# Sequence compression with three half-width products per pair of chunks in place of four

## What was changed

For sequences 1 to 7 the chunks of a page are split into even ones e and odd ones o. Block 2c is A e(c) + B o(c), and block 2c+1 is A o(c) + B e(c+1). Both contain (A+B) o(c), which is computed once ("both"); "even" adds A (e(c) - o(c)) and "odd" adds B (e(c+1) - o(c)). Each of the three products has 8 matmuls on 128 columns, for keys and for values. VectorE computes A+B once (wab), and the differences of sequence s+2 at the end of sequence s, the even ones in place in the page buffer, the odd ones in a new tile (step). ScalarE copies the result of "both" out of PSUM, and VectorE adds it to the other two results, which it reads from PSUM, straight into the tile of hidden units. Sequence 0 keeps its four products; its sums are written in the new order of columns, by three additions per kind in place of one. The host lays the pages out with even and odd chunks apart. The kernel's ring buffer 3 holds step, and rank has a tile of its own.

```diff
         cab0 = ring[3][:, 0:1024].rearrange("p (k h c) -> p k h c", k=2, h=2)
-        rank = view(ring[3][:, 0:NSLC // 2 * NSLC], NSLC // 2, NSLC)
-        cab = a.take(2, 2, 2 * P)
+        step = view(ring[3], NPAGE, 16, 8)
+        rank = a.take(NSLC // 2, NSLC)
+        msum = a.take(2, P)
         osb = a.take(3, P)
         grt = a.take(36)
-        assert a.lo <= prompt_end
+        wab = [a.take(8, P), view(sbuf[:, TOTAL - 1024:TOTAL], 8, P)]
...
-            def compress(s, quarters):
-                if 0 in quarters:
+            def compress(s, kind, products):
+                if (kind, products[0]) == (0, "both"):
                     pe.wait_ge(in_cmp[s % 2], 16 * NPAGE * (s // 2 + 1))
+                    pe.wait_ge(wab_ready, 1)
+                    pe.wait_ge(kvc_ready, s)
+                if (kind, products[0]) == (1, "both"):
                     pe.wait_ge(vnew_ready, s)
-                    pe.wait_ge(kvc_ready, s)
-                if 2 in quarters and s > 1:
-                    pe.wait_ge(seq_done, s - 1)
-                for quarter in quarters:
-                    kind, half = quarter // 2, quarter % 2
+                    if s > 1:
+                        pe.wait_ge(seq_done, s - 1)
+                for product in products:
+                    if product == "even":
+                        pe.wait_ge(diff_ready, 2 * (s - 1) + kind + 1)
+                    to = bank(6 + kind)[:, P * ORDER[product]:P * (ORDER[product] + 1)]
                     for lp in range(8):
-                        last = mm(bank(6 + kind)[:, 2 * P * half:2 * P * (half + 1)], w1[kind][:, 8 * half + lp, :],
-                                  page_cmp[s % 2][:, :, P * kind + 16 * lp:P * kind + 16 * lp + 16],
-                                  start=lp == 0, stop=lp == 7)
-                if 3 in quarters:
-                    last.then_inc(w1_used, 1)
+                        at = 8 * kind + lp
+                        w = dict(both=wab[kind][:, lp, :], even=w1[kind][:, lp, :], odd=w1[kind][:, 8 + lp, :])[product]
+                        x = dict(both=page_cmp[s % 2][:, :, 16 * at + 8:16 * at + 16],
+                                 even=page_cmp[s % 2][:, :, 16 * at:16 * at + 8], odd=step[:, :, at, :])[product]
+                        last = mm(to, w, x, start=lp == 0, stop=lp == 7)
+                if products[-1] == "odd":
+                    last.then_inc((key_done, w1_used)[kind], 1)
...
                 new_rows(s)
                 scores(s)
                 if more:
-                    compress(s + 1, (0,))
+                    compress(s + 1, 0, ("both",))
                 importance(s)
                 if more:
-                    compress(s + 1, (1,))
+                    compress(s + 1, 0, ("even", "odd"))
                 turn_window(s)
                 if more:
-                    compress(s + 1, (2,))
+                    compress(s + 1, 1, ("both", "even"))
                 window_values(s)
                 if more:
-                    compress(s + 1, (3,))
+                    compress(s + 1, 1, ("odd",))
                 values(s)
                 if more:
                     compressed(s + 1)
...
+        def hidden_first(dve):
 
             for kind in range(2):
-                h = [sums[:, kind, i, :].rearrange("p (k c) -> p k c", k=2) for i in range(2)]
-                dve.tensor_tensor(h[0][:, :, 0:NCB], h[0][:, :, 0:NCB], h[1][:, :, 1:NCB + 1], ALU.add)\
+                first, second = [cab0[:, kind, half, :].rearrange("p (g two j k) -> p g two j k", g=NPAGE, two=2, j=4)
+                                 for half in range(2)]
+                h = chid[:, kind, :, :].rearrange("p (g j two) k -> p g j two k", g=NPAGE, j=4)
+                dve.tensor_tensor(h[:, :, :, 0, :], first[:, :, 0, :, :], second[:, :, 1, :, :], ALU.add)
+                dve.tensor_tensor(h[:, :, 0:3, 1, :], first[:, :, 1, 0:3, :], second[:, :, 0, 1:4, :], ALU.add)
+                dve.tensor_tensor(h[:, 0:NPAGE - 1, 3, 1, :], first[:, 0:NPAGE - 1, 1, 3, :], second[:, 1:NPAGE, 0, 0, :], ALU.add)\
...
-            def halves(s):
-                act.wait_ge(w1_used, s + 1)
-                for kind in range(2):
-                    act.wait_ge(hsum_ready, 2 * s)
-                    for half in range(2):
-                        last = f(cab[:, kind, half, :].rearrange("p (k g c) -> p k g c", k=2, g=NPAGE),
-                                 bank(6 + kind)[:, 2 * P * half:2 * P * (half + 1)]
-                                 .rearrange("p (g k c) -> p k g c", k=2, g=NPAGE), ACT.Copy)
-                last.then_inc(cab_ready, 1)
...
+            def both_sum(s, kind):
+                act.wait_ge((key_done, w1_used)[kind], s + kind)
+                f(msum[:, kind, :], bank(6 + kind)[:, 0:P], ACT.Copy).then_inc(msum_ready, 1)
...
-            def half_sum(s):
-                dve.wait_ge(cab_ready, s)
-                add_halves(dve, cab)
+            def hidden_sums(s, kind):
+                dve.wait_ge(msum_ready, 2 * (s - 1) + kind + 1)
+                h = chid[:, kind, :, :].rearrange("p (c two) k -> p c two k", two=2)
+                for two, product in enumerate(("even", "odd")):
+                    part = bank(6 + kind)[:, P * ORDER[product]:P * (ORDER[product] + 1)]
+                    last = tt(h[:, :, two, :], part.rearrange("p (c k) -> p c k", k=2), view(msum[:, kind, :], P // 2, 2), ALU.add)
+                last.then_inc(hsum_ready, 1)
+
+            def differences(s):
+                dve.wait_ge(in_cmp[s % 2], 16 * NPAGE * (s // 2 + 1))
+                x = view(page_cmp[s % 2].rearrange("p g n -> p (g n)"), NPAGE, 16, 2, 8)
+                for kind in range(2):
+                    k = slice(8 * kind, 8 * kind + 8)
+                    even, odd = x[:, :, k, 0, :], x[:, :, k, 1, :]
+                    tt(step[:, :, k, 0:6], even[:, :, :, 2:8], odd[:, :, :, 0:6], ALU.subtract)
+                    own(tt(step[:, 0:NPAGE - 1, k, 6:8], even[:, 1:NPAGE, :, 0:2], odd[:, 0:NPAGE - 1, :, 6:8], ALU.subtract))
+                    tt(even, even, odd, ALU.subtract).then_inc(diff_ready, 1)
...
             queries(0)
+            for kind in range(2):
+                w = view(ring[kind], 16, P)
+                last = tt(wab[kind], w[:, 0:8, :], w[:, 8:16, :], ALU.add)
+            last.then_inc(wab_ready, 1)
+            own(dve.memset(step[:, NPAGE - 1, :, 6:8], 0.0))
+            differences(1)
...
                 over_halves(3).then_inc(smax_ready, 1)
+                if s < NS - 1:
+                    hidden_sums(s + 1, 0)
                 dve.wait_ge(zsum_done, s + 1)
                 own(dve.reciprocal(osc, bank(5)[:, 400:402]))
                 tt(osc, osc, gr[:, 0:2], ALU.mult).then_inc(os_ready, 1)
                 if s < NS - 1:
-                    half_sum(s + 1)
+                    hidden_sums(s + 1, 1)
+                if s < NS - 2:
+                    differences(s + 2)
...
-    ck = kv[:, :, 0:2].reshape(NPHYS, 8, 8, 2, 2, NKV, HD).transpose(0, 3, 6, 4, 2, 5, 1).reshape(NPHYS, P, 256)
+    ck = kv[:, :, 0:2].reshape(NPHYS, 4, 2, 8, 2, 2, NKV, HD).transpose(0, 4, 7, 5, 3, 2, 1, 6).reshape(NPHYS, P, 256)
```

More of the change, by code:

```diff
@@ L230, in build @@
         cab0 = ring[3][:, 0:1024].rearrange("p (k h c) -> p k h c", k=2, h=2)
-        rank = view(ring[3][:, 0:NSLC // 2 * NSLC], NSLC // 2, NSLC)
-        cab = a.take(2, 2, 2 * P)
+        step = view(ring[3], NPAGE, 16, 8)
+        rank = a.take(NSLC // 2, NSLC)
+        msum = a.take(2, P)
         osb = a.take(3, P)
         grt = a.take(36)
-        assert a.lo <= prompt_end
+        wab = [a.take(8, P), view(sbuf[:, TOTAL - 1024:TOTAL], 8, P)]
+        assert a.lo <= prompt_end and prompt_end + SAMPLE_T.size <= TOTAL - 1024
         a.lo = work0
-        chid = a.take(2, 2, P)
+        chid = a.take(2, P, 2)
         kc = a.take(2, P)
@@ L362, in build @@
         first_done, first_read = sem("first_done"), sem("first_read")
-        cab_ready, hsum_ready, hid_ready, kvc_done, kvc_ready = map(
-            sem, ("cab_ready", "hsum_ready", "hid_ready", "kvc_done", "kvc_ready"))
+        wab_ready, diff_ready, key_done, msum_ready, hsum_ready, hid_ready, kvc_done, kvc_ready = map(
+            sem, ("wab_ready", "diff_ready", "key_done", "msum_ready", "hsum_ready", "hid_ready", "kvc_done", "kvc_ready"))
+        ORDER = dict(both=0, even=1, odd=2)
         qb_ready, vnew_done, vnew_ready, sc_done, cmax_ready, cexp_ready, cp_ready, imp_done = map(
@@ L664, in first_halves @@
             for half in range(2):
-                last = act.activation(cab0[:, kind, half, :].rearrange("p (k g c) -> p k g c", k=2, g=NPAGE),
-                                      bank(7)[:, 2 * P * half:2 * P * (half + 1)]
-                                      .rearrange("p (g k c) -> p k g c", k=2, g=NPAGE), ACT.Copy)
+                last = act.activation(cab0[:, kind, half, :], bank(7)[:, 2 * P * half:2 * P * (half + 1)], ACT.Copy)
             last.then_inc(first_read, 1)
```

(32 more changed lines are left out.)

## The computation

```python
def compress_blocks(kv, pe, w1, w2):
    B, L, KH, D = kv.shape
    c = kv.reshape(B, L // CMP_STRIDE, CMP_STRIDE, KH, D)
    blocks = jnp.concatenate([c[:, :-1], c[:, 1:]], axis=2) + pe[None, None, :, None, :]
    hid = jax.nn.silu(jnp.einsum('bnlkd,ldf->bnkf', blocks, w1))
    return jnp.einsum('bnkf,fd->bnkd', hid, w2)
```

## Where the time went without the edit

| | |
|---|---|
| time, median of 3 runs | 1947.03 us (1941.33 to 1949.67) |
| profiled execution, its own time | 1950.25 us |
| its span in the trace | 1948.5 us |
| TensorE matmul busy | 1877.6 us (96%) |
| VectorE / ScalarE busy | 1005.8 us (52%) / 519.1 us (27%) |
| compression matmuls of sequences 1 to 7 (L922) | 106.0 us busy, 448 instructions |
| 397 to 422 us: TensorE / VectorE / ScalarE busy of 25 us | 24.75 / 9.90 / 8.84 us |
| granted TensorE clock, 340 to 372 us / 372 to 530 us | 0.84 / 1.00 |

### One profiled run, no edit

The page is one execution under the profiler, slowest core; times in us unless marked ns, Lnnn a source line. Parts: engine busy times, 40 slices in busy tenths (PEclk is TensorE's granted clock), DMA queues, the critical chain, the costliest instruction groups (busy, mean ns, idle before and its releaser), DMA issues.

```text
span 1948.5 us, 26443 instructions
## 1 busy us (share of the span) xinstructions
PE 1877.6 (96%) x10074; PEld 1507.7 (77%) x10074; DVE 1005.8 (52%) x2291; ACT 519.1 (27%) x1304; POOL 39.4 (2%) x48
## 2 busy tenths in 40 slices
PE   8999898999989999999999999999989999999997
PEld 7778555777768888888887787788867888888886
DVE  5441777343365454455436765565665544445443
ACT  2222876243422221100012523333341221210000
POOL 0000000000000000000010000000001000000001
PEclk9999999999989999999999999999988999999998
DMA  6624000666431222222224112200111222222211
GB/s 251 213 98 144 1 1 2 206 187 196 126 130 65 87 87 87 73 79 87 87 89 174 66 56 80 77 1 1 42 55 59 82 86 87 75 78 86 87 66 46
DMA packets 60798, 175.32 MB, mean 90 GB/s; under 512 B 6529, under 2 KB 39442, under 8 KB 47362
## 3 DMA queue, kind: packets, MB, share of 16 engines
q1 hardware_dynamic: 58050, 162.94, 25.0%
q0 software_dynamic: 2624, 10.70, 1.4%
HBM read 160.68 MB, written 12.93 MB: 89 GB/s over the span
## 4 chain that ended last, share of the span: by engine, by line
PE 88%; ACT 5%; DVE 4%; issue 2%; DMA 0%; POOL 0%; DVEq 0%; SPq 0%; POOLq 0%
PE psum L1864 60%; PE psum L922 5%; PE psum L1414 5%; ACT sbuf L820 2%; PE psum L775 1%; PE psum L1842 1%; PE psum L755 1%; PE psum L1941 1%; PE psum L973 1%; PE psum L657 1%; PE psum L1947 1%; PE psum L1460 1%; PE psum L1535 1%; PE psum L2015 1%; PE psum L1518 1%
## 5 line engine op out<-in xcount | busy, mean ns | idle before, releaser
L1864 PE MATMUL psum<-sbuf 128*128 128x272 f32 x5152 | 1200.2, 394 | 4.5 <-ACT sbuf L2156 1.4
L1864 PEld LDWEIGHTS psum<-sbuf 128*128 128x128 f32 x5152 | 975.0, 190 | 218.2 <-issue 12.4
L2106 ACT ACTIVATE sbuf<-sbuf 128x544 f32<-128x544 f32 x32 | 20.8, 649 | 396.9 <-DVE sbuf L2464 387.5
L1414 PE MATMUL psum<-sbuf 128*128 128x128 f32 (+3 forms) x828 | 110.8, 279 | 16.3 <-DVE sbuf L1690 7.5
L1414 PEld LDWEIGHTS psum<-sbuf 128*128 128x128 f32 (+3 forms) x828 | 98.6, 191 | 25.7 <-DVE sbuf L1690 9.5
L922 PE MATMUL psum<-sbuf 128*128 128x256 f32 x448 | 106.0, 387 | 0.0
L2343 DVE TENSOR_TENSOR sbuf<-sbuf 128x512 f32<-128x512 f32 x92 | 63.4, 689 | 72.0 <-PE psum L1864 71.8
L922 PEld LDWEIGHTS psum<-sbuf 128*128 128x128 f32 x448 | 82.5, 189 | 20.9 <-issue 7.7
L2347 DVE TENSOR_TENSOR sbuf<-sbuf 128x512 f32<-128x512 f32 x92 | 63.8, 693 | 52.2 <-PE psum L1864 50.5
L2192 ACT ACTIVATE sbuf<-psum 128x272 f32<-128x272 f32 x32 | 12.8, 399 | 192.0 <-PE psum L1864 192.0
L1577 ACT ACTIVATE sbuf<-psum 128x384 f32<-128x384 f32 (+2 forms) x76 | 36.2, 478 | 102.3 <-PE psum L1414 86.4
(11 more groups left out here) (408 smaller groups left out, 2044.1 us busy)
## 6 DMA issues: line engine op xcount, KB each, us to landing
sbuf<-in_w SPq DMA_DIRECT2D x100, 1024.0 KB, 4.9
sbuf<-in_pages SPq DMA_DIRECT2D x256, 128.0 KB, 2.7
sbuf<-in_mcache SPq DMA_DIRECT2D x2, 4096.0 KB, 16.1
sbuf<-in_win SPq DMA_DIRECT2D x8, 512.0 KB, 4.5
out_win_o<-sbuf POOLq DMA_DIRECT2D x8, 512.0 KB, 4.9
sbuf<-in_state SPq DMA_DIRECT2D x6, 512.0 KB, 5.6
out_state_s<-sbuf POOLq DMA_DIRECT2D x6, 512.0 KB, 3.0
sbuf<-in_x SPq DMA_DIRECT2D x1, 2176.0 KB, 13.8
```

The source lines that it names most:

```text
L1414: last = mm(bank(pair[x])[0:rows, width * (h - h0):width * (h - h0 + 1)], lhs(h), rhs(h), start=True, stop=True)
L1864: ins = mm(to, lhs(k), rhs(k), start=first and k == 0, stop=k == 3, skip_group_check=True)
```

## Measured

Faster: a run takes 0.94% less time than it did.

The kernel after the change took 1927.36 us (median of 4 runs, 1926.34 to 1927.87), against 1945.43 us (4 runs, 1941.33 to 1949.67) for the kernel before. The ratio is 0.9906 with a 95% interval of 0.9887 to 0.9926: 18.1 us faster.

What follows compares the result with a forecast made beforehand. The prediction took TensorE to bound the stage: 3.5 us from products and 0.4 us from the tail, 7 x 3.9 = 27 us, less 1 to 2 us, gave 25 us. It forecast 1922 us, range 1913 to 1936.

Steps and rivals of the forecast that it cites:

- What a product costs: TensorE's compression, each sequence: six products at 1.87 us, 11.2 us in place of 14.7, 3.5 us less.
- The tail: After the compression products: one ScalarE copy of 128 columns replaces four of 256, some 0.4 us more saved a sequence.
- VectorE's added work: Differences at each sequence's end: 4,064 columns, about 5 us, within VectorE's 6.19 us wait for the next scores.
- the pages would hold it up by about a microsecond: Page loads read by VectorE's differences: issued too early to delay them by more than about a microsecond.
- The way in which the change could have been slower: VectorE's cut-up differences take two to three times as long, delaying the next softmax 5 us: about 1957 us, chance 0.05.
- The start: Sequence 0: weight sums and first differences (7.5 us) delay VectorE once, behind TensorE's products; 1 to 2 us lost.
- The sum: Whole sample-sequence stage: 7 x 3.9 = 27 us, less 1 to 2 us at the start, 25 us gained.

## Afterwards

### Why the prediction was right, and where a size was off

The prediction was 1922 us with a range of 1913 to 1936 us; 1927.36 us was measured, and 1923.36 us in a second set of runs.

**The main cause** of the gain of 18 to 26 us is that TensorE bounds the stage of the sample sequences, and that a quarter of the columns of its compression products is gone: 11.50 us of products a sequence in place of 14.73 us, and 23.05 us from one sequence to the next in place of 26.48 us. With a fourth half-width product put back into the changed kernel, everything else of the change kept, the kernel took 1948.69 us beside 1949.84 us for the kernel before, a ratio of 1.0006 (0.9990 to 1.0022): the gain was gone.

**What a product costs.** The prediction took 117 ns from instruction to instruction at 128 columns, from eight transposes in a row, and had 1.87 us a product and 3.5 us saved a sequence. The six products took 11.50 us, so 3.23 us were saved. A product alone took 1.98 us, two in a row 3.77 us, and, with a fourth product put back, three in a row 5.56 us: each further one is 1.79 us, 112 ns an instruction, and some 0.19 us come once for each row. The six products stand in four rows, 6 x 1.79 + 4 x 0.19 = 11.50 us; the prediction priced all of them at the spacing of eight transposes in one row and did not count the starts of the rows. With one of the four full-width products left out of the kernel before, and nothing added, three of 3.68 us took 11.04 us and the period was 22.55 us: the narrower products cost 0.46 us a sequence more than the same columns at full width. The Trainium skill ("TensorE: Matmul & The Clock Gate", section "Back-to-back issue gap") gives the columns over 2.4 GHz plus 2.5 ns for the isolated gap, about 56 ns for 128 columns as an estimate, and about 81 ns for 128 columns in a sustained stream of weight loads and matmuls. The 112 ns measured for these fp32 instructions are above both, and the measurement decides.

**The tail** was expected to give 0.4 us a sequence and gave 0.24 us, 4.62 to 4.38 us. Of the two savings this is the one that was mis-sized most. The prediction let ScalarE copy the turned probabilities earlier once its own copies were fewer. The copies and additions of the half sums (1.22 and 0.77 us) did leave the path, but then ScalarE waits 0.52 us for TensorE's transposes, and the last small products and transposes (0.82 us) and the copies of the turned probabilities (0.77 us) came onto it. The kernel before with one product left out and nothing added has the same tail of 4.38 us.

**VectorE's added work** was expected to take about 5 us and to fit into a wait of 6.19 us. It took 4.99 us, from 391.45 to 396.44 us. That the pages would hold it up by about a microsecond was a little low: it waits 1.80 us for them, and 0.20 us of slack is left. With the differences left out for sequences 2 to 7 the kernel took 1923.52 us, beside 1923.36 us with them, and the period stayed at 23.05 us: right, they cost nothing. The way in which the change could have been slower, cut-up rows at two to three times the contiguous time, did not come: 768 columns in runs of 6 took 0.96 us and 1,024 in runs of 8 took 1.23 us, 1.2 ns a column as for contiguous rows (1.22 us for 1,024).

**The start.** One to two us were taken off for the weight sums and the first differences. The trace shows no such cost: from the scores of sequence 0 to those of sequence 1 it was 29.27 us before and 25.84 us after, 3.43 us less, just as between the later sequences. VectorE did start the first softmax late, behind the weight sums and differences, but TensorE was at the scores and the first product until then.

**The sum.** By the trace the change is worth 7 x 3.43 = 24.0 us; 25 us were predicted. That these lie so close is in part luck: the prediction had 3.9 us a sequence, 3.3 us too much over seven, and took off 1 to 2 us for a start that cost nothing. 18.1 and 26.5 us were measured by the medians of two sets of runs of the same kernel. Part of that spread is the kernel before, at 1945.43 us in one set and 1949.84 us in the other; by the ratios (0.9906 and 0.9874) the gains are 18.3 and 24.6 us.

One trace of the kernel before and one of the changed kernel in each set show gains and losses of some us in stretches that the change does not touch. In the first trace of the changed kernel the products of the first 40 us ran 3.3 us later than in the trace of the kernel before (the first began at 16.3 against 14.4 us, the last at 40.9 against 37.6 us), with a granted clock of 0.88 from 20 to 30 us; and the clock fell to 0.50 for some 7 us among the sequences, 3.2 us lost. In the second trace the first is not there (37.3 us) and the clock is full among sequences 1 to 7. Yet the second execution was only 1.9 us shorter (1924.2 against 1926.1 us), for behind the scores of the last sequence it took 1415.3 us, and the first 1411.1 us. The kernel before took 1416.1 us there, on the same work. The two long ones come out of a stretch at 0.50 some 9 us later. Ten us of that place, 930 us behind the last scores, in the kernel before:

```profile
core 0: us, PE busy (x) PEld busy (x) DVE busy (x) ACT busy (x) POOL busy (x), PEclk, DMA share, GB/s
1462.37:1472.37 10.00, 10.00 (x29) 7.61 (x28) 5.62 (x9) 0.00 (x0) 0.50 (x1) 0.50 0.14 52
```

The same place in the first trace of the changed kernel:

```profile
1445.04:1455.04 10.00, 8.42 (x39) 6.11 (x39) 6.01 (x10) 0.00 (x0) 0.00 (x0) 0.96 0.14 52
```

So the 22.4 us between these two spans are, but for rounding, 24.0 us of the change, less 3.2 us by the fall among the sequences, less 3.5 us ahead of them (scores of sequence 0 at 347.71 against 344.22 us), and 5.0 us more behind them. How often each of these comes, and so what makes up the difference of the medians, was not shown, since most runs have no trace.

### What to carry to other kernels

In a stage that TensorE bounds, an algebraic form with fewer columns is worth those columns at the measured spacing of the instructions, even if it doubles the number of weight loads per column, as long as the new width's cost is read from rows of that width, with the start of each row of products counted apart: here a product of half the columns, standing alone, cost 54% of the time (1.98 against 3.68 us), and 1.79 us as a further one in a row. Work moved to another engine is free exactly as long as it fits into that engine's wait before the next step of the chain: check its inputs' arrival too, since here a late page took 1.8 us of a 6.2 us wait. When a copy is taken out of a tail, look for what the engine will wait for next, and count only up to there.

### What the runs showed of the hardware

The granted clock fell to 0.50 for some 7 us in a stretch in which TensorE was busy all but 0.2 us of 10 us, in two of three traces with the same instructions on TensorE, and in one not at all; it cost 3.2 us. Behind the sample sequences, in work that the change does not touch, one execution of each kernel came out of a stretch at 0.50 some 9 us later than another execution of the changed kernel, and both took 4 to 5 us longer there. The Trainium skill ("TensorE: Matmul & The Clock Gate", section "What's actually happening") ties the clock to how busy the engine has been, and says that the point at which it changes from slow to full varies. The traces agree that this point varies between executions, by the 9 us just named. As to the first, the rows of busy time show no difference between the executions that fell and the one that did not, so the cause of the fall is open.

Weight loads for every 128 columns cost little here: each further product of 16 instructions took 1.79 us, 112 ns for a weight load and 128 columns, where a lone product on 256 columns took 3.68 us, 230 ns for a weight load and 256 columns. A lone product on 128 columns took 1.98 us, 124 ns an instruction.
